# Start addresses of SBUF tiles brought to one remainder, and modulation vectors summed by TensorE as rows in column tiles

### What does this kernel compute?

```python
c_act = jax.nn.silu(c)                                   # (1, 1024)
cond = c_act @ ada_w + ada_b                             # 6 vectors of 1024
shift1, scale1, gate1, shift2, scale2, gate2 = split(cond, 6)
h = modulate(rmsnorm(x, norm1_g), shift1, scale1)
z = h @ w_in + b_in                                      # then two mixers: spatial gating, conv
x = x + gate1 * (y @ w_out)
h2 = modulate(rmsnorm(x, norm2_g), shift2, scale2)
x = x + gate2 * ((silu(g_ff) * up_ff) @ w_ffn_out)       # g_ff, up_ff = h2 @ w_ffn_in
shift_f, scale_f = split(c_act @ ada_f_w + ada_f_b, 2)
x = modulate(rmsnorm(x, norm_f_g), shift_f, scale_f)
```

### What was edited?

Two things. First, `ident` moves ahead of `vec_sb`, a tile of 16 bytes a row (`row_group`, 32 with rounding) is added and `pad_to_row` shrinks, so that the small tiles take 3,072 bytes, 6 x 512, and the stages' region begins at 121,984, with remainder 128. Second, the vectors 2 to 7 are summed in another way, in three steps: `ada_rows` (4 matmuls with 32 columns of ones stationary and 256 columns of the accumulator moving, each into 32 other partitions of the bank), a copy of 128x256 from PSUM to SBUF (`ada_flatten` on ScalarE; for j = 4 on VectorE), and, a block or two later, `ada_turn` (2 matmuls that turn the rows into the 8 columns). To place the turns behind a first block, the first group of four blocks of `ffi0` and of `ffo0` is taken out of its loop. VectorE reads vector 5 together with 6 and 7.

```diff
+        IDN = sb("ident", [P, P])
         VEC = sb("vec_sb", [P, NVEC])
...
-        IDN = sb("ident", [P, P])
...
+        SEL4 = sb("row_group", [P, 4])
+        AE = [RAW[3][:, D:D + 2 * P], RAW[2][:, D:D + 2 * P]] + [HS[:, 0, 2 * P * i:2 * P * i + 2 * P] for i in range(2)]
...
-        PAD = sb("pad_to_row", [P, 21])
+        PAD = sb("pad_to_row", [P, 8])
...
+            chain(pool.memset(SEL4[:, :], 0.0))
+            for g in range(4):
+                chain(pool.memset(SEL4[32 * g:32 * g + 32, g:g + 1], 1.0 / 32))
...
-            pool.wait_ge(ada_sum, 6)
+            pool.wait_ge(ada_row, 4)
             chain(pool.memset(LACC, 0.0))
...
+            def ada_rows(j, sem_, count):
+                pe_.wait_ge(sem_, count)
+                acc = AAC[:, j % 2, :] if j < ADA_N - 2 else LACC[:, j - ADA_N + 2, :]
+                bank = PS[4] if j == ADA_N - 1 else PS[5]
+                for g in range(4):
+                    m = pe_.matmul(bank[32 * g:32 * g + 32, P:3 * P].rearrange("p (c m) -> p c m", c=2), ONE[:, 0:32],
+                                   acc.rearrange("p (c g m) -> p g c m", c=2, g=4)[:, g], start=True, stop=True)
+                m.then_inc(ada_row, 1)
+            def ada_turn(j):
+                pe_.wait_ge(ada_flat, j - 1)
+                for c in range(2):
+                    m = pe_.matmul(PS[5][:, C * j + 4 * c:C * j + 4 * c + 4], AE[max(j - 4, 0)][:, c * P:(c + 1) * P],
+                                   SEL4[:, :], start=True, stop=True)
+                m.then_inc(ada_sum, 1)
...
                 if n in (7, 13):
-                    j = 2 + n // 13
-                    ada_sums(j, PS[5], ada_used, C * (j - 1))
+                    ada_rows(2 + n // 13, ada_used, C * (1 + n // 13))
+                if n in (9, 15):
+                    ada_turn(2 + n // 15)
...
+                if n == 4:
+                    ada_rows(4, ada_used, C * 3)
                 if n == 6:
-                    ada_sums(4, PS[5], ada_used, C * 3)
+                    ada_turn(4)
             pe_sum_last(nj["n2"])
             pe_bcast(nj["n2"])
-            ada_sums(5, PS[5], ada_used, C * 4)
-            pe_phase("ffi0", HH, HL, nj["n2"].lo)
-            for j in range(2):
-                ada_sums(ADA_N - 2 + j, PS[5], late_used, C * (j + 1))
-            pe_down("ffo0", ff[0]["hid_lo"])
+            ada_rows(5, ada_used, C * 4)
+            pe_phase("ffi0", HH, HL, nj["n2"].lo, lambda: ada_turn(5))
+            ada_rows(6, late_used, C)
+            ada_rows(7, late_used, 2 * C)
+            def last_turns():
+                ada_turn(6)
+                ada_turn(7)
+            pe_down("ffo0", ff[0]["hid_lo"], last_turns)
...
+            def ada_flatten(j):
+                act.wait_ge(ada_row, j - 1)
+                act.activation(AE[max(j - 4, 0)], (PS[4] if j == ADA_N - 1 else PS[5])[:, P:3 * P], ACT.Copy).then_inc(ada_flat, 1)
...
+                if n in (8, 14):
+                    ada_flatten(2 + n // 14)
...
             act_parts(nj["n2"], C, shift=lambda k: MOD[:, 24 + k:25 + k])
+            ada_flatten(5)
             phase_splits("ffi0", act, act_step, lambda g, t: act_ffi("ffi0", ff[0], g, t))
+            ada_flatten(6)
+            ada_flatten(7)
...
+                if n == 5:
+                    dve.wait_ge(ada_row, 3)
+                    dve.tensor_copy(AE[0], PS[5][:, P:3 * P]).then_inc(ada_flat, 1)
...
-            dve.wait_ge(ada_sum, 6)
-            dve.tensor_tensor(MOD[:, 40:48], PS[5][:, 40:48], VEC[:, COL["ada_b"] + 40:COL["ada_b"] + 48], ALU.add).then_inc(mod_ready, 1)
             phase_splits("ffi0", dve, dve_step, lambda g, t: dve_ffi("ffi0", ff[0], g, t))
             dve.wait_ge(ff[0]["hid_lo"], CF)
             dve.wait_ge(ada_sum, ADA_N)
-            dve.tensor_tensor(MOD[:, 48:64], PS[5][:, 48:64], VEC[:, COL["ada_b"] + 48:COL["ada_b"] + 64], ALU.add).then_inc(mod_ready, 1)
+            dve.tensor_tensor(MOD[:, 40:64], PS[5][:, 40:64], VEC[:, COL["ada_b"] + 40:COL["ada_b"] + 64], ALU.add).then_inc(mod_ready, 1)
```

More of the change, by code:

```diff
@@ L212, in build_program @@
         ada_sum = sem("ada_vector_summed")
+        ada_row, ada_flat = sem("ada_rows_summed"), sem("ada_rows_in_sbuf")
         ld_x, ld_vec, ld_ln, ld_ws, ld_bs, ld_att = (sem(n) for n in (
@@ L337, in block, with pe_phase, up @@
             last.then_inc(mm, 1)
-        def pe_phase(name, hi, lo, ready):
-            with nc.tensor.Fori(0, G[name]) as g:
+        def pe_phase(name, hi, lo, ready, behind_first):
+            def up(g, t, lows=None):
+                nc.tensor.wait_ge(ev[t % 2], O0[name] // 2 + 2 * g + t // 2)
+                block(N0[name] + 4 * g + t, t % 2, C, hi, lo, 0, PS[t % 2], True, True, lows)
+            for t in range(4):
+                up(0, t, ready if t == 0 else None)
+                if t == 0:
+                    behind_first()
+            with nc.tensor.Fori(1, G[name]) as g:
                 for t in range(4):
-                    nc.tensor.wait_ge(ev[t % 2], O0[name] // 2 + 2 * g + t // 2)
-                    block(N0[name] + 4 * g + t, t % 2, C, hi, lo, 0, PS[t % 2], True, True,
-                          ready if t == 0 else None)
+                    up(g, t)
         def pe_phase_renewed(name, q):
@@ L381, in pe_phase_renewed, with pe_down, down @@
                     later(g, t)
-        def pe_down(name, hid_ready):
-            with nc.tensor.Fori(0, G[name]) as g:
-                for t in range(4):
[L387 to L391, removed]
+        def pe_down(name, hid_ready, behind_first=None):
+            def down(g, t):
+                if t % 2 == 0:
+                    nc.tensor.wait_ge(ev[t // 2], O0[name] // 2 + g)
+                nc.tensor.wait_ge(hid_ready, KH * (t % 2 + 1))
+                block(N0[name] + 4 * g + t, t % 2, KH, FH, FL, KH * (t % 2), PS[t // 2],
+                      t % 2 == 0, t % 2 == 1)
+            if behind_first is not None:
+                for t in range(4):
+                    down(0, t)
+                    if t == 0:
+                        behind_first()
+            with nc.tensor.Fori(0 if behind_first is None else 1, G[name]) as g:
+                for t in range(4):
+                    down(g, t)
         def pe_sum(nj_):
@@ L1689, in ada_add @@
                 if k == 0:
-                    dve.wait_ge(ada_sum, j + 1)
+                    if j < 2:
+                        dve.wait_ge(ada_sum, j + 1)
+                    else:
+                        dve.wait_ge(ada_row, j - 1)
                     dve.tensor_scalar(AAC[:, j % 2, :], AWB[:, i % 4, :], CACT[:, 0:1], None, ALU.mult).then_inc(ada_used, 1)
@@ L1836, in _ @@
             dve.wait_ge(ada_sum, ADA_N)
-            dve.tensor_tensor(MOD[:, 48:64], PS[5][:, 48:64], VEC[:, COL["ada_b"] + 48:COL["ada_b"] + 64], ALU.add).then_inc(mod_ready, 1)
+            dve.tensor_tensor(MOD[:, 40:64], PS[5][:, 40:64], VEC[:, COL["ada_b"] + 40:COL["ada_b"] + 64], ALU.add).then_inc(mod_ready, 1)
+            dve.wait_ge(mod_ready, 8)
+            gain(2, 56, "normf").then_inc(mod_ready, 1)
             dve.wait_ge(mod_ready, 9)
-            gain(2, 56, "normf").then_inc(mod_ready, 1)
-            dve.wait_ge(mod_ready, 10)
             b_ = MOD[:, 48:56]
```

### What does the profiler show before the change?

One profiled execution on the slowest core, in us unless ns is written; L12 is line 12 of the kernel. 1 busy time (PEld: TensorE's weight loads), 2 busy tenths in 40 slices (PEclk: granted clock), 3 DMA queues, 4 the chain that ended last, 5 costly groups with the idle time before them and its releaser, 6 DMA issues.

```text
span 1809.8 us, 22072 instructions
## 1 busy us (share of the span) xinstructions
PE 1711.8 (95%) x8153; PEld 1340.0 (74%) x8153; DVE 915.3 (51%) x1368; ACT 657.7 (36%) x937; POOL 180.7 (10%) x178
## 2 busy tenths in 40 slices
PE   2999899999999989999998999999999899999996
PEld 1667678888888867666667788888888688888885
DVE  6865685543333362565566744444335744444223
ACT  1324334444322251445455444443225433323221
POOL 5001119920000040000000000002000000000000
PEclk9999889999999989999999899999998799999998
DMA  7555154532322241111102132233222023223221
GB/s 284 209 187 171 37 196 151 180 110 94 115 98 96 74 92 62 48 47 36 36 24 82 58 101 96 93 103 113 96 65 76 24 96 102 93 95 121 89 78 46
DMA packets 49111, 179.73 MB, mean 99 GB/s; under 512 B 5984, under 2 KB 6656, under 8 KB 48928
## 3 DMA queue, kind: packets, MB, share of 16 engines
q1 hardware_dynamic: 44896, 166.75, 27.2%
q0 software_dynamic: 3008, 10.59, 2.1%
q10 hardware_dynamic: 1152, 1.66, 0.3%
HBM read 173.56 MB, written 2.10 MB: 97 GB/s over the span
## 4 chain that ended last, share of the span: by engine, by line
PE 68%; issue 22%; DVE 7%; ACT 1%; DMA 1%; ACTq 1%; POOL 1%; POOLq 0%; DVEq 0%; SPq 0%
PE bank L332 16%; PE bank L333 15%; PE bank L334 15%; PE bank L1208 3%; PE bank L1209 2%; PE bank L1210 2%; PE bank L1268 2%; PE bank L1312 2%; PE bank L1288 1%; DVE ada_acc L1664 1%; PE bank L1368 1%; PE bank L1191 1%; PE bank L1050 1%; DMA raw<-in_ada_w 1%; DVE w_lo L271 1%
## 5 line engine op out<-in xcount | busy, mean ns | idle before, releaser
L271 DVE TENSOR_TENSOR w_lo<-raw,w_hi 128x1024 fp32r<-128x1024 f32 (+1 forms) x236 | 322.7, 1368 | 643.1 <-ACT w_hi L267 642.9
L332 PE MATMUL bank<-h_hi,w_hi 128*128 128x512 f32 x1232 | 487.6, 396 | 5.1 <-DVE h_lo L519 1.8
L333 PE MATMUL bank<-h_lo,w_hi 128*128 128x512 f32 x1232 | 481.7, 391 | 0.0
L334 PE MATMUL bank<-h_hi,w_lo 128*128 128x512 f32 x1232 | 481.6, 391 | 0.0
L267 ACT ACTIVATE w_hi<-raw 128x1024 fp32r<-128x1024 f32 (+1 forms) x236 | 265.4, 1125 | 571.6 <-PE bank L334 496.9
L332 PEld LDWEIGHTS bank<-h_hi,w_hi 128*128 128x128 f32 x1232 | 232.5, 189 | 64.3 <-issue 6.8
L334 PEld LDWEIGHTS bank<-h_hi,w_lo 128*128 128x128 f32 x1232 | 232.5, 189 | 48.7
L333 PEld LDWEIGHTS bank<-h_lo,w_hi 128*128 128x128 f32 x1232 | 232.6, 189 | 47.5 <-issue 1.0
L332 PE MATMUL bank<-hid_hi,w_hi 128*128 128x512 f32 x528 | 208.7, 395 | 0.0
L334 PE MATMUL bank<-hid_hi,w_lo 128*128 128x512 f32 x528 | 208.6, 395 | 0.0
L333 PE MATMUL bank<-hid_lo,w_hi 128*128 128x512 f32 x528 | 208.6, 395 | 0.0
(11 more groups left out here) (325 smaller groups left out, 1936.5 us busy)
## 6 DMA issues: line engine op xcount, KB each, us to landing
raw<-in_f2i SPq DMA_DIRECT2D x88, 512.0 KB, 3.2
raw<-in_ffi SPq DMA_DIRECT2D x44, 512.0 KB, 3.3
raw<-in_f2o SPq DMA_DIRECT2D x32, 704.0 KB, 4.0
ada_w<-in_ada_w SPq DMA_DIRECT2D x32, 512.0 KB, 4.3
raw<-in_att_w SPq DMA_DIRECT2D x24, 512.0 KB, 3.3
raw<-in_ffo SPq DMA_DIRECT2D x16, 704.0 KB, 4.1
raw<-in_ada_w SPq DMA_DIRECT2D x16, 512.0 KB, 4.7
raw<-in_w_in SPq DMA_DIRECT2D x16, 512.0 KB, 5.4
```

The costliest lines, as they stand in the source:

```text
L271: nc.vector.tensor_tensor(WL[par][:, 0:kc * P], RAW[s][:, 0:kc * P], WH[par][:, 0:kc * P].bitcast(F32), ALU.subtract).then_inc(wlo, 1)
L332: pe_.matmul(bank[:, :], w_h, hi[:, k0 + k, :], start=start and k == 0, stop=False)
L333: pe_.matmul(bank[:, :], w_h, lo[:, k0 + k, :], start=False, stop=False)
L334: last = pe_.matmul(bank[:, :], w_l, hi[:, k0 + k, :], start=False, stop=stop and k == kc - 1)
```

### What were the times without the change?

| tiles | before | after the change |
|---|---|---|
| `raw`, `w_hi`, `w_lo`, `x_res`, `h_hi`, `h_lo`, `tmp` | 128 | 128 |
| `hid_hi`, `hid_lo`, `m_out`, `ao_hi`, `ao_lo`, `scores`, `p_t`, `w1b`, `ke` | 160 | 128 |
| `ada_acc` | 192 | 160 |
| `ident` | 480 | 128 |
| `ones` | 480 | 480 |

### What was expected?

TensorE's queue of matmuls was taken as the bound, by their number and start-to-start spacing. Terms -10.5, -1.3 and -2.4 made -14.2 us, from the median 1814.5 to 1800.3 us; range 1795 to 1807.

### Did it help?

The edit hardly moved the run time (-0.46%).

The changed kernel takes **1805.26 us** (median of 9 runs, 1801.42 to 1808.46) against 1814.85 us for the kernel before (9 runs, 1808.65 to 1817.86): a ratio of 0.9954 with a 95% interval of 0.9942 to 0.9966, so 8.3 us less by the ratio and 9.6 by the medians. Its profiled execution spans 1802.9 us, 6.9 less than before. The forecast of 1800.3 had the sign and lay 5 us too low.

The account below looks back on a forecast made before the run.

Parts of the forecast that it names:

- The first part: Stages' region to remainder 128: `hid` and `ao` matmuls 6.6 ns closer, -10.5 us in `ffo0` to `ffo2`, -1.3 in `att_out`.
- The first rival: Pace of `hid` and `ao` doesn't follow the remainder, perhaps the region's place in SBUF instead: 1812.1 us; chance 0.12.
- The prices of the small matmuls: TensorE's new sums: 0.6 us for one vector's rows, 0.45 to 0.5 us for each turn.
- third rival: Column tiles of the new rows run one after another: summing change costs 2.4 us, time 1805.1 us; chance 0.06.
- Vector 2: Sum after block 7: -1.8 for the old sum, +0.6 rows, +0.5 turn, so -0.7 us.
- Vector 3: Sum after block 13: 0, since TensorE waits for `conv` anyway and the turn falls in idle time behind block 15.
- Vector 4: Sum in `w_out`: -0.7 us, with VectorE's copy after its step 5.
- The start of `ffi0`: Removing vector 5's old sum worth 0, its new turn behind the first block +0.5 us; POOL's earlier accumulation never waited for.
- VectorE's chain at the start of `ffo0`: After both turns, nine small operations (2.5 us), then third block's `w_lo`: hidden with 3.4 us to spare.
- Vectors 6 and 7: Sums at the `ffi0`/`ffo0` boundary: old 3.49 us replaced by rows and two turns, so -1.5 us.
- The second rival: Half clock for some 10 us behind column tiles in four dense places, about 5 us lost each: 1820 us; chance 0.04.
- The second part: Vectors 2 to 7 summed by rows, copy and turn: -2.4 us in all, bounds +2.4 and -5.

Follow-up runs that it names:

- the kernel with both waits mended: Changed kernel with POOL's accumulation of vectors 6 and 7 held until the last `h_lo`, and VectorE's vector 4 copy at step 5's start: 1796.95 us, again 1797.28.

### Why was the prediction right in sign and 5 us off?

- **What bounds the kernel, and how to see the change's worth** (the spacing instead of the duration): right. The page's mean durations barely tell the stages apart.
- **The first part, -10.5 and -1.3 us**: right, -12.1 us measured alone. The reading that `hid` against `w_hi` would become what `h` against `w_hi` is held to a tenth of a nanosecond. The rule weighed there (the Trainium skill, "SBUF — State Buffer", section "Who interferes with whom": TensorE has two independent read ports and never waits on anyone) would have left 1812; the measurement decides against it, 226.7 ns against 233.3 for 32 bytes. The first rival, that it is the region and not its remainder, fell with the same number.
- **`ident` worth nothing**: right. Without its move the gain is 12.1 us, and its matmuls have a mean of 276 ns with the move and 280 without, where the kernel before had 279.
- **The prices of the small matmuls**: right within 0.2 us. Rows 0.77 us (forecast 0.6), two vectors' rows about 1.0 (1.0), a turn 0.4 to 0.5 (0.45 to 0.5). Column tiles overlap, so the third rival fell.
- **Vector 2, -0.7 us**: right, -0.8.
- **Vector 3 worth 0**: right. The wait for `conv` grew from 0.83 to 1.96 us, and the turn fell into TensorE's idle time.
- **Vector 4, -0.7 us**: wrong. "VectorE's copy in `w_out` stands after its step 5, when it has one accumulation to do instead of two": the step counted VectorE's work in step 5 and not how late it comes to it. TensorE waited 2.27 us, with 3.4 us of half clock behind; moving the copy brought 3.6 us. And with the wait gone the vector is still worth 0 and not 0.7, by the table: TensorE then waits 1.2 us for ScalarE's `tmp` at the norm's sum (254.29 in the kernel with the early copy) where it waited 0.7 before. The end of `w_out` isn't TensorE's alone.
- **The start of `ffi0`, +0.5 us**: wrong, the largest error. "POOL's late accumulation starts 2 us earlier and is never waited for": both halves are true (2.6 us, no wait), and the conclusion isn't. POOL slowed the VectorE operations that TensorE waits for. The trace of before had the sign of it, in that wait for an `h_lo` of 0.81 us: the operation took 1.07 us instead of 0.75, and POOL's first had just begun. (It is the block's seventh chunk that waited there, not its last, as the prediction has it; the last started at 273.30.) Keeping POOL off brought 5.2 us. The turn itself cost 0.4 of the 0.5.
- **VectorE's chain at the start of `ffo0` hidden**: right. It ran from 523.51, `w_lo` of the third block was done by 527.6, and block 1, from 523.27 on, takes 7.5 us; I had it start at 518.0, and what shifted it was the delay from `ffi0`.
- **Vectors 6 and 7, -1.5 us**: right, -1.4 by the table.
- **The second rival, half clock behind column tiles**: two new stretches came, but behind TensorE's waits (246.8 and 274.1), not behind the column tiles at 232 and 513. One of 3.4 us at 137.6 has no wait ahead of it, only a convolution and the turn of vector 2. The same instructions are followed by one in one profile of the kernel with both waits mended and by none in the other, so it isn't the column tiles' doing alone. As a mechanism for every place the rival fell. Its price of half of each stretch fits: at half clock the matmuls start 0.43 us apart (247.35 to 249.91, six starts) instead of 0.23.
- **The second part as a sum, -2.4 us**: measured +1.2 alone. The two waits account for more than the error. That the kernel with both mended has 0.9918 (0.9899 to 0.9938) and 0.991 of before, and the forecast was 0.9922, is in part luck: the sums' own working gave 1.8 us instead of 2.4, and the granted clock made it up.
- **The chances**: they don't add up. 0.78, 0.06 and 0.01 make 0.85 for faster, where the prediction has 0.84, and 0.11 is then the rest of the first rival. It changes nothing in the forecast.

### What carries over to other kernels?

When a queue of like matmuls bounds a kernel, compare start-to-start distances between stages at one clock; a few nanoseconds that sort by tile point to the tiles' addresses, and a pad of some bytes is the cheapest experiment there is. When an instruction that releases another engine becomes faster, follow what that engine does with the time: work that is off the path can still slow an operation that the path needs, and then it should be made to wait. And a copy that stands between two steps of the bounding engine must be placed by when its engine really arrives there, read from the trace, not by how much it has to do in that step. And when two kernels differ by more than the stretches that the edit touches, compare the granted clock of their runs before the edit gets the credit.

### What did the runs show of the hardware that was not expected?

- For fp32r matmuls of 512 columns with fresh weights, the distance from start to start depends on the start address of the moving tile, here with the weights at remainder 128 by 512: 226.7 ns with the moving tile 0 or 256 bytes past that remainder, 229.0 at 64, 233.3 at 32, 96 and 128. I had expected a period of 512 or mere alignment.
- A VectorE operation with two SBUF inputs that takes 0.75 us took about 2.1 us beside POOL operations of 1024 columns (two in 4.17 us). In this trace that happened under POOL's `tensor_tensor` of 2.38 us and the following `tensor_scalar` of 2.86. Not every one beside POOL is slowed: the `h_lo` that began at 270.14, in the last half microsecond of POOL's first `tensor_scalar`, took 0.74.
- A wait of TensorE of 2.3 us in a dense stage was followed by 3.4 us at half clock in each of the three kernels that have it, and cost 3.6 us in all, 1.6 times its length.
